# Causal attention: the diagonal's key blocks packed into nine units for twelve, and the attention weights fetched a chunk earlier

### Which function is being tuned?

```python
def token_mixer(xn, positions, w_in, ret_gn_w, mla_q_norm, w_uq, mla_kv_norm, w_ukv, w_o):
    proj = xn @ w_in
    ...                       # retention over rq, rk, rv, rg; cq, ckv, kr for attention
    qh = (rmsnorm(cq, mla_q_norm) @ w_uq).reshape(B, S, 8, 96)
    q = concatenate([qh[..., :64], rope(qh[..., 64:], positions)])
    kvh = (rmsnorm(ckv, mla_kv_norm) @ w_ukv).reshape(B, S, 8, 128)
    k = concatenate([kvh[..., :64], rope(kr)]);  v = kvh[..., 64:]
    mla_out = mla_causal(q, k, v)       # softmax(q k^T / sqrt(96)) v over keys <= row
    return concatenate([ret_out, mla_out]) @ w_o
```

### Which lines change?

In group g the own block of chunk 2g, the three others of chunk 2g and the same of chunk 2g+1 were eight key blocks. The odd row block sees all of chunk 2g; of the three other blocks of each chunk, each pair (i-th of 2g, i-th of 2g+1) is needed exactly once: by the even row block or by the odd one. One product per pair with the queries multiplied by ones or zeros gives that score tile, and the values are picked in the same way. A step "both" of 1024 columns holds eight units, a step "own" of 128 columns the ninth. For the heads after the first, a group begins with these two steps and ends with the whole chunks.

```diff
+def pick(r):                                    # VectorE, some steps ahead of the group
+    e.wait_ge(p_sc, both_step[r - 2] + 1)       # r >= 2
+    e.wait_ge(v_it, max(place[q], place[v of kc], place[v of kc + 1]))
+    e.wait_ge(p_pv, both_step[r - 3] + 1)       # r >= 3
+    e.tensor_tensor(out=QM[r % 2], in0=q4.unsqueeze(2).to_broadcast([128, 2, 3, 128]), in1=pick4, op=ALU.mult)
+    e.tensor_tensor(out=VP[r % 3][:, :, :, 0:65], in0=v4[:, :, 1:4, 0:65], in1=pick4[:, :, :, 0:65], op=ALU.mult).then_inc(v_pk, 1)
 def mask(t):
-    p3 = PTS[t % 4][:, 0:4 * n].rearrange("p (j q) -> p j q", j=4)[:, :, 0:128]
-    e.tensor_tensor(out=p3, in0=p3, in1=am3[...], op=ALU.mult)
+    p = PTS[t % 4][:, 0:128]
+    e.tensor_tensor(out=p, in0=p, in1=tri, op=ALU.mult)

 steps:
-    for kc in range(2 * g + 2): steps.append((h, g, kc))
+    steps += full + [own, both] if h == 0 else [both, own] + full
 width (columns of the exponential):
-    512 if kc == 2 * g + 1 else 1024
+    {"full": 1024, "both": 1024, "own": 128}[kind]

 scores, step "both":
+    e.wait_ge(v_pk, 8 * h + g + 1)
+    e.matmul(ps[:, 0:256], lhsT=key(4 * kc), rhs=rows, start=True, stop=True)
+    for j in range(1, 4):
+        e.matmul(ps[:, (j + 1) * 128:(j + 2) * 128], lhsT=key(4 * kc + j), rhs=odd, start=True, stop=True)
+    for j in range(1, 4):
+        e.matmul(ps[:, (j + 4) * 128:(j + 5) * 128], lhsT=key(4 * kc + j), rhs=qm[:, 0, j - 1, :], start=True, stop=False)
+        e.matmul(ps[:, (j + 4) * 128:(j + 5) * 128], lhsT=key(4 * kc + 4 + j), rhs=qm[:, 1, j - 1, :], start=False, stop=True)
 scores, step "own":
+    e.matmul(ps[:, 0:128], lhsT=key(4 * kc), rhs=odd, start=True, stop=True)
 values, step "both": 5 products with v, 6 with the picked values; step "own": 1

 GpSimd, stage 1, chunk 15, behind its query sum (was: behind the last chunk):
+    e.dma_start(out=uq_raw, in_=w_uq)           # contiguous, into the buffer of an old chunk
+    e.dma_start(out=am_raw, in_=amask)
+    e.wait_ge(a_sx, NB - 1)
+    e.dma_start(out=ukv_raw, in_=w_ukv)         # contiguous
-    (four strided DMAs of w_ukv, three of w_uq, one of amask)
 VectorE, end of stage 1:
     carry_on(NCH - 1)
+    (wait for the DMAs; scale w_ukv and w_uq into place, copy the mask)
     group_stats(NCH - 1)
     group_norm(NCH - 1)
-    (copy 4 x 512 columns of cs; wait for the DMAs; scale w_ukv and w_uq in place)
 ScalarE, end of stage 1:
+    (copy 4 x 512 columns of cs)
```

More of the change, by code:

```diff
@@ L77, in build_program @@
     before = din("before", [128, 8])
-    amask = din("amask", [128, 8 * 128])
+    amask = din("amask", [128, 7 * 128])
     rope_inv = din("rope_inv", [128, 80])
@@ L83, in build_program @@
     mla_q_norm = din("mla_q_norm", [384])
-    w_uq = din("w_uq", [384, 768])
+    w_uq = din("w_uq", [128, 3 * 768])
     mla_kv_norm = din("mla_kv_norm", [256])
-    w_ukv = din("w_ukv", [256, 1024])
+    w_ukv = din("w_ukv", [128, 2048])
     w_o = din("w_o", [D, D])
@@ L229, in build_program @@
     d_am, d_aw, d_an, d_pf, g_pad, a_pad, p_pad = sem("d_am"), sem("d_aw"), sem("d_an"), sem("d_pf"), sem("g_pad"), sem("a_pad"), sem("p_pad")
+    v_aw = sem("v_aw")
     w_ukv_sb = A.t[:, m_attw:m_attw + 1024].bitcast(BF16)
@@ L236, in build_program @@
     m_am = m_attw + 4608 + 3 * 2624 + 4096 + 2048
-    am = A.t[:, m_am:m_am + 512].bitcast(BF16)
+    am = A.t[:, m_am:m_am + 448].bitcast(BF16)
+    uq_raw = XT[0].rearrange("p k t -> p (k t)")[:, 0:2304]
+    uq_raw4 = uq_raw.rearrange("p (k h d) -> p k h d", k=3, h=8)
+    am_raw = XT[0].rearrange("p k t -> p (k t)")[:, 2304:2304 + 896]
+    ukv_raw = XS[0].bitcast(BF16)
+    ukv_raw3 = ukv_raw.rearrange("p (k n) -> p k n", k=2)
     pad = A.t[:, m_ph12:m_ph12 + 2048].rearrange("p (b c) -> p b c", b=NOWN)
@@ L540, in act_stage1 @@
         e.activation(out=gnst[:, 36:40], in_=gnst[:, 32:36], func=AF.Sqrt).then_inc(a_gn, 1)
+        e.wait_ge(v_aw, 1)
+        for b in range(4):
+            e.wait_ge(p_pad, b + 1)
+            e.copy(out=cs[:, b * 512:(b + 1) * 512], in_=banks[b])
         e.wait_ge(p_tro, c)
@@ L677, in dve_stage1 @@
         carry_on(NCH - 1)
+        e.wait_ge(p_ck, NB)
+        e.wait_ge(p_cq, NCH)
+        e.wait_ge(d_an, 32)
+        e.wait_ge(d_aw, 32)
+        for kc in range(2):
+            e.tensor_scalar(out=w_ukv3[:, kc, :], in0=ukv_raw3[:, kc, :], scalar1=kvn[:, kc:kc + 1], scalar2=None, op0=ALU.mult)
+        for kc in range(3):
+            for to, fr, n in ((0, 0, 96), (96, 80, 16), (112, 64, 16)):
+                ins = e.tensor_scalar(out=wq4[:, kc, :, to:to + n], in0=uq_raw4[:, kc, :, fr:fr + n], scalar1=qn[:, kc:kc + 1], scalar2=None, op0=ALU.mult)
+        e.wait_ge(a_trig, NCH)
+        e.wait_ge(a_vm, 3 * NCH)
+        e.wait_ge(a_sd, NCH)
+        e.wait_ge(g_kr, NCH)
+        e.wait_ge(d_am, 16)
+        e.tensor_copy(out=am, in_=am_raw).then_inc(v_aw, 1)
         group_stats(NCH - 1)
         group_norm(NCH - 1)
[L680 to L693, removed]
     def pool_stage1(e):
@@ L791, in pool_stage1 @@
                 e.tensor_tensor(out=qb, in0=QT1, in1=QT2, op=ALU.add).then_inc(g_qb, 1)
+                if c == NCH - 1:
+                    e.wait_ge(p_ck, 4 * c)
+                    e.dma_start(out=uq_raw, in_=w_uq).then_inc(d_aw, 16)
+                    e.dma_start(out=am_raw, in_=amask).then_inc(d_am, 16)
+                    e.wait_ge(a_sx, NB - 1)
+                    e.dma_start(out=ukv_raw, in_=w_ukv).then_inc(d_aw, 16)
             if s == 1:
@@ L803, in pool_stage1 @@
         e.memset(pad[:, :, 0:64], SM_SCALE).then_inc(g_pad, 1)
[L804 to L816, removed]
         gated(NCH - 1)
@@ L846, in build_program @@
     A.f32(512)
-    am3 = am.rearrange("p (i q) -> p i q", i=8)
+    tri = am[:, 0:128]
+    pick4 = am[:, 128:896].rearrange("p (a i q) -> p a i q", a=2, i=3)
     PTS = [A.bf(1024) for _ in range(4)]
@@ L850, in build_program @@
     rden = A.f32(4)
+    QM = [A.bf(768).rearrange("p (a i q) -> p a i q", a=2, i=3) for _ in range(2)]
+    VP = [A.bf(6 * 66).rearrange("p (a i d) -> p a i d", a=2, i=3) for _ in range(3)]
     KTS = [KT_A, KT_B, w_o_sb]
@@ L864, in build_program @@
     p_it, v_it, p_sc, a_exp, p_pv, v_on = sem("p_it"), sem("v_it"), sem("p_sc"), sem("a_exp"), sem("p_pv"), sem("v_on")
+    v_pk = sem("v_pk")
     steps = []
@@ L868, in build_program @@
         for g in range(NG):
-            for kc in range(2 * g + 2):
-                steps.append((h, g, kc))
+            full = [(h, g, "full", kc) for kc in range(2 * g)]
+            both, own = (h, g, "both", 2 * g), (h, g, "own", 2 * g + 1)
+            steps += full + [own, both] if h == 0 else [both, own] + full
     NT = len(steps)
@@ L875, in first_step @@
         return PER * h + g * (g + 1)
-    def width(t):
[L881 to L886, removed]
+    both_step = [t for t in range(NT) if steps[t][2] == "both"]
+    masked = [t for t in range(NT) if steps[t][2] != "full"]
+    LEAD = 6
+    pick_turn = [max(t - (4 if steps[t][0] == 0 else LEAD), -1) for t in both_step]
+    for r in range(62, -1, -1):
+        pick_turn[r] = min(pick_turn[r], pick_turn[r + 1])
+    def width(t):
+        return {"full": 1024, "both": 1024, "own": 128}[steps[t][2]]
     def needed_at(it):
@@ L891, in needed_at @@
         if kind == "q":
-            return first_step(h, 2 * i) - 3
-        t = first_step(2 * h, i // 2) + i
-        return t - 3 if kind == "k" else t + 1
+            return min([t - 4 for t in range(NT) if steps[t][0] == h and steps[t][1] in (2 * i, 2 * i + 1)]
+                       + [pick_turn[8 * h + g] for g in (2 * i, 2 * i + 1)])
+        use = [t for t in range(NT) if steps[t][0] == 2 * h and (steps[t][3] == i or (steps[t][2] == "both" and i == steps[t][3] + 1))]
+        if kind == "k":
+            return min(use) - 4
+        return min([t for t in use] + [pick_turn[8 * 2 * h + i // 2]])
     order = []
@@ L907, in build_program @@
     order.sort(key=lambda o: (o[0], o[1]))
+    due = {}
+    for need, start, it in reversed(order):
+        due[it] = max(start, min(need, min(due.values()) - 1 if due else NT + 3))
     items = [("q", 0, 0), ("k", 0, 0), ("v", 0, 0), ("k", 0, 1), ("v", 0, 1)]
@@ L914, in build_program @@
         since += 1
-        for _ in range(2):
+        while True:
             able = [o for o in waiting if o[1] <= t]
@@ L919, in build_program @@
             need, start, it = able[0]
-            busy = t < NT and (diagonal(t) or (t + 1 < NT and diagonal(t + 1)))
+            busy = t < NT and (t in masked or t + 1 in masked)
             pace = 2 if it[0] == "o" or need < t + 14 or it[1] in (3, 6, 7) else 3
-            if need <= t + 2 or t >= NT or (since >= pace and not busy):
+            if due[it] <= t or t >= NT or (since >= pace and not busy):
+                assert t <= need
                 waiting.remove(able[0])
@@ L938, in bank_of, with group_start, group_end @@
         return banks[w] if w < PRO else banks[7]
-    def last(t):
-        h, g, kc = steps[t]
```

(105 more changed lines are left out.)

### What does the profiler show before the change?

How to read it: one execution, slowest core, us unless ns; L and a number is a source line. 1 busy time by engine, 2 the same in 40 slices (tenths; PEclk the granted TensorE clock), 3 DMA queues, 4 the chain that set the end, 5 groups by cost and what they waited for, 6 DMA issues and landing times. The chain is left out here.

```text
span 1740.5 us, 37589 instructions; the slowest of 8 cores (1729.1 to 1740.5 us)
## 1 busy us (share of the span) xinstructions
PE 1554.5 (89%) x13332; PEld 940.0 (54%) x13472; DVE 748.5 (43%) x1743; ACT 1012.6 (58%) x1547; POOL 461.3 (27%) x517
## 2 busy tenths in 40 slices
PE   1599999999985999999999988869999999999998
PEld 0255555554554777777777775434444444444443
DVE  1467676767664544544544521542221221222233
ACT  3556666565644899999999997761221221221342
POOL 2566666766550000000000210550010110100144
PEclk8799999999997999999999999989999999999999
DMA  9644435453415000000002394788130220320762
GB/s 269 171 110 110 115 105 122 110 117 103 98 9 73 2 2 2 3 2 2 2 2 30 55 169 100 271 242 174 31 145 1 67 109 1 104 73 8 202 234 113
DMA packets 54197, 159.22 MB, mean 91 GB/s; under 512 B 14464, under 2 KB 16512, under 8 KB 50816
## 3 DMA queue, kind: packets, MB, share of 16 engines
q1 hardware_dynamic: 34464, 115.58, 19.6%
q0 software_dynamic: 19552, 41.23, 15.1%
HBM read 162.37 MB, written 33.55 MB: 113 GB/s over the span
## 5 line engine op out<-in xcount | busy, mean ns | idle before, releaser
L1070 ACT ACTIVATE arena<-ps 128x1024 bf16<-128x1024 f32 x576 | 508.8, 1052 | 24.2 <-PE ps L1038 22.2
L274 PE MATMUL ps<-arena 128*128 128x512 bf16 (+2 forms) x1841 | 359.9, 351 | 17.8 <-DVE arena L673 13.7
L1021 PE MATMUL ps<-arena 128*128 128x256 bf16 (+1 forms) x2304 | 331.6, 266 | 14.2 <-ACT arena L1070 4.9
L274 PEld LDWEIGHTS ps<-arena 128*128 128x128 bf16 x1888 | 180.3, 97 | 185.1 <-issue 20.3
L1038 PE MATMUL ps<-arena 128*128 128x65 bf16 x4352 | 226.2, 193 | 10.4 <-DVE arena L1107 3.9
L1021 PEld LDWEIGHTS ps<-arena 128*128 128x128 bf16 x2304 | 186.9, 96 | 64.5 <-issue 32.0
L1038 PEld LDWEIGHTS ps<-arena 128*128 128x128 bf16 x4352 | 201.8, 97 | 36.2 <-issue 24.9
L1476 ACT ACTIVATE arena<-ps 128x512 f32<-128x512 f32 x88 | 52.6, 598 | 240.5 <-PE ps L1405 240.4
L1403 PE MATMUL ps<-arena 128*128 128x512 bf16 x704 | 168.5, 380 | 2.8 <-DVE arena L1546 1.7
L1405 PE MATMUL ps<-arena 128*128 128x512 bf16 x704 | 167.3, 378 | 0.0
L1526 DVE TENSOR_TENSOR arena<-arena,ps 128x512 bf16<-128x512 f32 x88 | 60.4, 688 | 236.5 <-ACT arena L1476 236.5
(11 more groups left out here) (205 smaller groups left out, 2007.4 us busy)
## 6 DMA issues: line engine op xcount, KB each, us to landing
arena<-x_all SPq DMA_DIRECT2D x80, 512.0 KB, 3.5
arena<-x_turned POOLq DMA_DIRECT2D x16, 1024.0 KB, 10.0
hs<-arena SPq DMA_DIRECT2D x28, 512.0 KB, 3.1
arena<-hs SPq DMA_DIRECT2D x28, 512.0 KB, 5.1
arena<-w_in SPq DMA_DIRECT2D x8, 1360.0 KB, 23.5
out<-arena SPq DMA_DIRECT2D x16, 512.0 KB, 2.6
end<-arena SPq DMA_DIRECT2D x12, 512.0 KB, 3.9
arena<-end SPq DMA_DIRECT2D x12, 512.0 KB, 13.9
```

The source lines that it names most:

```text
L274: ins = e.matmul(bank[:, 0:ncols], lhsT=xt[:, kc, t], rhs=w_in3[:, kc, c0:c0 + ncols], start=(kc == 0), stop=(kc == 7))
L1021: ins = e.matmul(ps[:, j * n:(j + 1) * n], lhsT=KTS[h % 3][:, blk * 128:(blk + 1) * 128], rhs=QT3[:, h % 2, q], start=True, stop=True)
L1070: e.activation(out=PTS[t % 4][:, 0:n], in_=pairs[t % 3][:, 0:n], func=AF.Exp).then_inc(a_exp, 1)
```

### How fast was the old version?

| what | us |
|---|---|
| profiled execution: time | 1742.3 |
| its span on the slowest core | 1740.5 |
| TensorE busy in the span | 1554.5 (89%) |
| ScalarE busy in the span | 1012.6 (58%) |
| VectorE busy in the span | 748.5 (43%) |
| exponentials (L1070, 576): busy / idle before them | 508.8 / 24.2 |
| score matmuls (L1021, 2304): busy | 331.6 |
| value matmuls (L1038, 4352): busy | 226.2 |
| mask products (L1096, 128): busy | 51.9 |

### Did it help?

The edit cost 4.3% of the run time.

The changed kernel takes 1820.28 us (median of five runs, 1814.44 to 1943.55) beside 1739.23 us before (five runs). The ratio is 1.0431, 95% interval 1.0377 to 1.0486: 4.3% slower, about 75 us. Two of the five executions were disturbed on one die; the ratio leaves them out, so it is a little under that of the medians.

What follows compares the result with a forecast made beforehand. ScalarE was taken to bound the attention loop, with TensorE about as full. From 1739.35 us, 8 for the seam, 14 for the loop and 1 for the last group were subtracted: 1716 us, range 1702 to 1729.

Steps and rivals of the forecast that it cites:

- About 9 us less: Seam between projection and attention: earlier transfers and scaling start stage 2 about 9 us sooner; the first pick gives back 1.
- The 1 us hoped for behind the last group: End of the attention loop: 1 us less, because the last group no longer ends in two masks.
- ScalarE bounds it: Attention loop: ScalarE, busy 194.24 of 200 us, sets the time; each of 64 groups saves 0.31 us, 20 in all.
- 14 us stay: Attention loop: of ScalarE's 20 us saving, part turns into waits on the about equally full TensorE; 14 us remain.
- VectorE has room: Attention loop: VectorE, at half load, can trade two 512-column masks for a 128-column one and products of 768 and 390.
- The way named to the other side: Attention loop: picks delay evacuations, TensorE stalls 0.5 us at 64 diagonals, head 0 grows 5; near 1752 us, slower 0.06.

### Why was the prediction wrong?

It forecast 1716 us, 1702 to 1729, faster with 0.90. The kernel became 4.3% slower: the seam gave its 10 us, and the attention loop grew by 85 us where it was to shrink by 15. The step that failed is the loop's: of the 20 us of work that ScalarE loses, the forecast let 6 turn into waits on TensorE. ScalarE's idle time before its exponentials grew by 93 us (24.2 to 117.3).

**The main cause: the schedule of the projections did not keep pace with the new order.** With the diagonal first, a group needs the keys of both its chunks at its first step. In heads 2 and 4, where keys for two more heads are projected, the last of these keys are ready only just in time for three groups: they are projected one turn of TensorE's loop ahead of the scores that need them. Before, no key projection stood closer than four turns there. Each key projection goes through one PSUM bank that VectorE empties; two in a row, with a pick of VectorE's between them, took 5.3 us in a stretch of head 2, and ScalarE stood still for 4.7 us until the scores behind them were made. The three such groups of each head begin with stops of ScalarE of 2.2 to 4.7 us, 21 us in all; no other group of these heads begins with more than 1.4. Heads 2 and 4 grew from 66.9 and 65.4 us to 87.2 and 83.1. Spacing the projections two steps apart everywhere (some were three apart), which leaves every key of these heads five turns or more, brought both to 69 us, the loop from 618 to 591 us and the loss of the kernel from 4.3% to 2.9%; leaving the picks after the third group out left both heads at 86 and 83 us. This is the largest single piece that one edit took back.

**The second: picks in the path of head 0.** There the picked values must exist before the scores, so value projections that used to be needed only by the value product now stand ahead of the diagonal's scores. The kernel after, timeline of one group of head 0 (L1025 projects values, L1135 empties the bank, L1157 and L1158 are the pick, L1056 the scores):

```profile
572.41 0.61 PE L1025 MATMUL ps<-arena 128*128 128x128 bf16 x8 [0.71 <-DVE arena L1135]
...
573.46 0.41 DVE L1135 CAST arena<-ps 128x256 bf16<-128x256 f32 x1
574.05 0.56 DVE L1157 TENSOR_TENSOR arena<-arena 128x768 bf16<-128x768 bf16 x1 [0.17 <-DVE arena L1135]
574.52 0.36 DVE L1158 TENSOR_TENSOR arena<-arena 128x390 bf16<-128x390 bf16 x1
575.14 0.27 PE L1056 MATMUL ps<-arena 128*128 128x256 bf16 x1 [2.13 <-DVE arena L1158]
...
576.31 1.02 ACT L1120 ACTIVATE arena<-ps 128x1024 bf16<-128x1024 f32 x1 [4.18 <-PE ps L1088]
```

With the projections evenly spaced and no pick in the loop, head 0 fell from 111 to 94 us; it was 80 before. What holds the other 14 us was not isolated; the earlier need of the keys and the lower clock (0.89 in that head, 0.96 before) are candidates.

**The third: a group's hand-over lost its cover.** Between two groups the one accumulator changes hands: VectorE must normalise the old group before TensorE may add the first values of the new one. ScalarE works on meanwhile, as far as its four buffers for exponentials reach. The 128-column step gives it 0.17 us of work (a pair of both steps takes 1.19 us, the long one 1.02) but takes one of the four buffers, like a long one. So the group's fifth exponential comes before its buffer is free again, and stops for 0.40 us in nearly every group of head 7, more than the 0.33 us that the group saved. With a fifth buffer, on the even spacing, head 7 took 62 us for 66, and heads 1 to 7 together fell by about 13 us. That leaves them some 14 us over the kernel before. There most stops end on score matmuls, but TensorE is not fuller than it was: in head 1 it was busy for 60.0 of 66.8 us, before for 59.0 of 62.9, and it stood 3.5 us in waits that the profile puts down to VectorE's mask products and normalisations, before 0.5. That these waits are the cause was not tried.

The three edits, the spacing alone and the other two each on top of it, stand for some 57 of the 85 us (27 in the whole loop, 17.5 in head 0, 13 in heads 1 to 7). No run combined all three, and the rest is open.

Point by point:

- "About 9 us less" at the seam, by fetching and scaling the weights earlier: right. With this part alone the kernel took 1729 us, 0.7% less. The 1 us hoped for behind the last group did not show: head 7 grew from 63.7 to 65.7 us.
- "ScalarE bounds it", and 20 us of its work go: the term itself is right, 64 times 0.50 minus 0.17 us is 21 us. Busy time fell by only 8.2 us, mostly since an exponential after a stop costs 1.02 us where one in a row costs 0.92, and the stops rose from 44 to 138: 94 times 0.10 is 9.4 us. The Trainium skill (ScalarE: Activation LUTs, "What ACT_TABLE_LOAD costs") has 186 ns plus 0.833 ns for each element and an overlap of about 93 ns between neighbours; the trace agrees, with 1.02 us for 1024 columns, 0.28 for 128 and 0.10 of overlap (1.02 against 0.92).
- "14 us stay", 6 of 20 going into waits on TensorE: the step that failed. It carried ScalarE's 97% busy time in the middle of the loop over to a kernel with other deadlines. In the old kernel every key, value and query of the heads after the first stood ready two or more turns ahead; the diff moved the deadlines forward, to one turn for some keys of heads 2 and 4, and the forecast priced engines, not distances.
- "VectorE has room": true of its load (about half), beside the point. It is the latency of its picks and evacuations that counted: in head 2 the matmuls of a key projection ended at 717.4 us, and VectorE began to empty the bank at 718.1, behind a pick and a mask product.
- The way named to the other side, picks that delay evacuations and stalls of TensorE at each diagonal, was the right kind. It was priced at 37 us and 0.06, with head 0 at 5 us for 30; it missed that late projections would cost heads 2 and 4 another 38.

### What carries over to other kernels?

When a change reorders a software pipeline, list for each produced tile how many turns lie between its production and its first use, before and after; here keys one turn ahead of their scores cost stops of 2.2 to 4.7 us, though the engine that delayed them, VectorE, was busy for 43% of the span. A look-ahead counted in steps is only as long as its steps, so a short step takes cover away from whatever stands behind it, and its saving has to be set against that. The Trainium skill (Perfetto Trace Analysis, "Optimization Strategy") says that a gap that repeats on the engine that should be full can mean too few buffers; the trace agrees in head 7, where the 0.40 us per group went with a fifth buffer.

### What did the runs show that was not expected?

TensorE's clock fell to the lower of its two levels in the stalls and stayed there for a while. Windows of the kernel after in head 2; columns: window, length, busy time (and instructions) of TensorE, its weight loads, VectorE, ScalarE and GpSimd, granted clock, DMA share, GB/s:

```profile
718.00:719.00 1.00, 0.19 (x1) 0.10 (x1) 0.99 (x4) 0.31 (x1) 0.00 (x0) 1.00 0.06 16
719.00:720.00 1.00, 0.36 (x1) 0.14 (x2) 0.50 (x1) 0.71 (x1) 0.00 (x0) 0.73 0.00 0
...
721.00:722.00 1.00, 0.00 (x0) 0.00 (x0) 0.99 (x2) 0.00 (x0) 0.00 (x0) 0.50 0.00 0
...
723.00:724.00 1.00, 1.00 (x15) 1.00 (x14) 0.00 (x0) 0.00 (x0) 0.00 (x0) 0.50 0.00 0
```

From 717.9 to 719.6 us TensorE ran one matmul of 0.19 us; late in that stretch the clock went from 1.00 to 0.50, and it was still there when the engine was full again, so the work behind the stall was slowed too: eight value matmuls that take 0.40 us at 1.00 (at 714.0 us) took 0.65 at 0.50 (at 723.6 us). The head's mean was 0.92 with the stalls and 1.00 when the projections were spaced evenly.
